# Layer 1's queries and keys laid out by residue, ALiBi by multiplication, and joined edge tiles

**Profiler page.** One profiled execution on the slowest core, in us unless ns is written; L12 is line 12 of the kernel. 1 busy time (PEld: TensorE's weight loads), 2 busy tenths in 40 slices (PEclk: granted clock), 3 DMA queues, 4 the chain that ended last, 5 costly groups with the idle time before them and its releaser, 6 DMA issues.

```text
span 4651.8 us, 70375 instructions; the slowest of 8 cores (4629.4 to 4651.8 us)
## 1 busy us (share of the span) xinstructions
PE 4243.6 (91%) x25248; PEld 2101.6 (45%) x25248; DVE 2203.0 (47%) x3395; ACT 1313.0 (28%) x2403; POOL 283.2 (6%) x494
## 2 busy tenths in 40 slices
PE   5788999999999997999967899999999999979998
PEld 2333444455555553444423334444545454534443
DVE  3654222555656566223356532326565656552234
ACT  3553011232222324100246530112322222241112
POOL 1000000100000000000010000001000000000000
PEclk9999999999999998999989999999999999979998
DMA  5012133111111112222330122130111111122211
GB/s 120 1 28 33 27 44 44 17 24 22 26 22 26 22 24 32 36 36 39 87 100 6 22 41 36 27 48 15 26 21 26 22 26 19 27 32 32 44 26 73
DMA packets 84972, 160.01 MB, mean 34 GB/s; under 512 B 8736, under 2 KB 8736, under 8 KB 84640
## 3 DMA queue, kind: packets, MB, share of 16 engines
q0 software_dynamic: 66816, 121.66, 18.0%
q1 hardware_dynamic: 17824, 33.84, 2.4%
HBM read 260.33 MB, written 16.78 MB: 60 GB/s over the span
## 4 chain that ended last, share of the span: by engine, by line
PE 82%; DVE 6%; ACT 5%; issue 5%; DMA 2%; ACTq 0%; DVEq 0%; POOL 0%; SPq 0%; POOLq 0%
PE ps L563 26%; PE ps L586 14%; PE ps L574 13%; PE ps L600 8%; PE ps L621 5%; PE ps L498 3%; PE ps L617 2%; PE ps L551 2%; PE ps L646 2%; PE ps L661 2%; DVE xT L819 2%; ACT PT L753 1%; PE ps L538 1%; PE ps L648 1%; PE ps L486 1%
## 5 line engine op out<-in xcount | busy, mean ns | idle before, releaser
L563 PE MATMUL ps<-A,RING 128*128 128x512 bf16 x5632 | 1242.9, 383 | 23.5 <-DVE A L831 16.6
L563 PEld LDWEIGHTS ps<-A,RING 128*128 128x128 bf16 x5632 | 554.0, 98 | 706.3 <-issue 55.2
L753 ACT ACTIVATE PT<-ps 128x512 bf16<-128x512 f32 (+3 forms) x864 | 400.9, 466 | 1284.1 <-PE ps L621 1269.8
L586 PE MATMUL ps<-A,RING 128*128 128x512 bf16 x3072 | 719.9, 388 | 39.6 <-DVE SCR L906 33.5
L884 DVE TENSOR_TENSOR SCR<-ps,PT 128x512 bf16<-128x512 f32 x352 | 243.3, 691 | 971.2 <-PE ps L563 971.2
L819 DVE TENSOR_TENSOR xT<-ps,xT 128x512 f32<-128x512 f32 x704 | 471.0, 688 | 392.8 <-PE ps L574 309.6
L574 PE MATMUL ps<-SCR 128*128 128x512 bf16 x2816 | 632.2, 384 | 0.0
L742 ACT ACTIVATE PT<-ps 128x512 bf16<-128x512 f32 x352 | 210.2, 597 | 1388.2 <-PE ps L563 1388.1
L586 PEld LDWEIGHTS ps<-A,RING 128*128 128x128 bf16 x3072 | 303.3, 100 | 429.6 <-issue 116.1
L574 PEld LDWEIGHTS ps<-SCR 128*128 128x128 bf16 x2816 | 278.0, 99 | 340.3 <-issue 34.5
L600 PEld LDWEIGHTS ps<-RING,A 128*128 128x128 bf16 x6144 | 394.0, 120 | 68.7 <-issue 48.5
(11 more groups left out here) (76 smaller groups left out, 3136.7 us busy)
## 6 DMA issues: line engine op xcount, KB each, us to landing
RING<-wts POOLq DMA_DIRECT2D x360, 256.0 KB, 4.3
SCR<-wts POOLq DMA_DIRECT2D x104, 256.0 KB, 8.8
xT<-xin SPq DMA_DIRECT2D x8, 2048.0 KB, 18.9
yout<-SCR SPq DMA_DIRECT2D x64, 256.0 KB, 2.5
SCR<-sink SPq DMA_DIRECT2D x1, 256.0 KB, 3.0
GAINS<-gains SPq DMA_DIRECT2D x1, 20.0 KB, 1.9
```

Of the source, the lines that this page charges most:

```text
L563: mm = nc.tensor.matmul(PS[b][:, :], P.slot_proj(n, kc), P.A[:, kc, tsl(tb)], start=(kc == 0), stop=(kc == 7))
L586: mm = nc.tensor.matmul(PS[b][:, :], P.slot_proj(n, kc), P.A[:, kc, tsl(tb)], start=(kc == 0), stop=(kc == 7))
L753: nc.scalar.activation(out=P.PT[:, q, :].rearrange("p (h n) -> p h n", h=2)[:, :, 0:N], in_=PS[b][:, :].rearrange("p (h n) -> p h n", h=2) ...
```

**Old kernel.**

| quantity | value |
|---|---|
| median of 3 runs (lowest, highest) | 4701.6 us (4645.08, 5001.12) |
| the profiled execution's own time | 4652.81 us |
| its span on the slowest core | 4651.8 us |
| spans of the 8 cores | 4629.4 to 4651.8 us |
| busy: TensorE, weight loads | 4243.6 us (91%), 2101.6 us (45%) |
| busy: VectorE, ScalarE, GpSimd | 2203.0 us (47%), 1313.0 us (28%), 283.2 us (6%) |
| chain of waits that ended last | PE 82%, DVE 6%, ACT 5%, issue 5%, DMA 2% |

**Reference program.**

```python
DILATED_GROUPS = ((128, 1), (512, 4), (2048, 16))
qkv = (h @ w_qkv).reshape(b, s, 3, 3, 16, 64)
for gi, (win, dil) in enumerate(DILATED_GROUPS):
    q, k, v = (to_residue(qkv[:, :, gi, n], dil) for n in range(3))   # positions r, r+dil, r+2*dil, ... become one sequence
    # inside a residue: |t - s| <= 64, scores q.k / 8 - slope[head] * dil * |t - s|
    o, lse = banded_attention(q, k, v, slopes, dil, win // (2 * dil), 64)
    outs.append(from_residue(o, b, dil)); lses.append(from_residue(lse, b, dil))
wts = softmax(stack(lses), axis=0)
out = einsum('gbsh,gbshd->bshd', wts, stack(outs)) @ w_out
```

**Modification.** Queries and keys are written to SBUF residue by residue: the copy out of PSUM reads in order and writes each residue to its own run of columns, so the score matmuls read both without a stride. The copies of the queries go from VectorE to ScalarE. The identity matmul with the ALiBi table is gone: ScalarE makes a table of exponentials for each item, and VectorE multiplies the exponential of the scores with it. Small tiles share one bank and one exponential: the edges of group 0, and pairs of tiles in group 2. The values are multiplied in one piece for each tile and head. The steps of all items form one flat list with the scores one tile ahead of the exponential and the values one tile behind it; the filler (projections in halves, then the output projection) is spread evenly over an item's tiles. The output projection's weights come after the next item's in the ring. The core of the diff:

```diff
 def tiles1(g, B):
+    L = T // GROUPS[g][1]
+    if g == 0:
+        lists = [[n for n in (4 * B - 1, 4 * B) if n >= 0], [4 * B + 1], [4 * B + 2], [n for n in (4 * B + 3, 4 * B + 4) if n < 16]]
+    elif g == 1:
+        lists = [[4 * B + m] for m in range(4)]
+    else:
+        lists = [[4 * B, 4 * B + 1], [4 * B + 2, 4 * B + 3]]
     out = []
+    for ns in lists:
+        tile, col = [], 0
+        for n in ns:
+            r = 128 * n // L
+            lo, hi = max(128 * n - 64, r * L, 512 * B), min(128 * n + 192, r * L + L, 512 * B + 512)
+            tile.append((n, lo, hi, col))
+            col += 2 * (hi - lo)
+        out.append(tile)
     return out
+def part1(row, part):
+    n, lo, hi, col = part
+    return row[:, col:col + 2 * (hi - lo)].rearrange("p (h n) -> p h n", h=2)
...
 def layer1(si):
+    flat = []
     for i, (j, g) in enumerate(ITEMS):
+        tiles = [(i, B, t) for B in range(4) for t in range(len(tiles1(g, B)))]
+        fill = project(i + 1) if i + 1 < len(ITEMS) else []
+        if g == 1 and j >= 2 and j % 2 == 0:
+            fill += outproj(j // 2 - 1)
+        share = spread(len(fill), len(tiles))
+        pre = finalize(j - 1) if g == 0 and j > 0 else []
+        for k, tile in enumerate(tiles):
+            flat.append((tile, pre[2 * k - 2:2 * k] if k > 0 else [], fill[slice(*share[k])]))
+    yield ("S1", si) + flat[0][0] + (0,)
+    for k in range(len(flat) + 1):
+        if k + 1 < len(flat):
+            yield ("S1", si) + flat[k + 1][0] + ((k + 1) % 2,)
+        if k < len(flat):
+            yield ("X1", si) + flat[k][0] + (k % 2,)
+            for st in chain(flat[k][1], flat[k][2]):
+                yield st
+        if k > 0:
+            i, B, t = flat[k - 1][0]
+            od = ((2, 3), (4, 5))[B % 2]
+            yield ("P1", si, i, B, t, od)
+            if t == len(tiles1(ITEMS[i][1], B)) - 1:
+                yield ("acc1", si, i, B, od)
...
+def residues(row, dil):
+    return row.rearrange("p (r s) -> p s r", r=dil)
+def in_order(row, dil):
+    return row.rearrange("p (s r) -> p s r", r=dil)
...
 # TensorE, scores
-            nc.tensor.matmul(ps[:, :, 0:N], P.ID[:, :], P.RDXY[:, i % 2, :, jlo:jlo + N], start=True, stop=False,
-                             skip_group_check=True)
-            nc.tensor.matmul(ps[:, :, 0:N], P.K1[:, i % 2, k0:k0 + dil * 127 + 1:dil],
-                             P.QXY[:, i % 2, :, q0:q0 + dil * (N - 1) + 1:dil], start=False, stop=True,
-                             skip_group_check=True).then_inc(*S["pe_s"].up((si, 1, i, B, t)))
+            for k, part in enumerate(tiles1(ITEMS[i][1], B)[t]):
+                n, lo, hi, col = part
+                mm = nc.tensor.matmul(part1(PS[b], part), P.K1[:, i % 2, 128 * n:128 * n + 128], P.QXY[:, i % 2, :, lo:hi],
+                                      start=(k == 0), stop=True, skip_group_check=True)
 # TensorE, values
-            for x, y in pieces:
...
+            for k, part in enumerate(tiles1(ITEMS[i][1], B)[t]):
+                n, lo, hi, col = part
+                for h in range(2):
+                    mm = nc.tensor.matmul(PS[od[h]][:, lo - 512 * B:hi - 512 * B], P.V1[:, i % 2, n, 64 * h:64 * h + 128],
+                                          part1(pt, part)[:, h], start=(t == 0 and k == 0), stop=True, skip_group_check=True)
 # ScalarE
+        elif kind == "tab1":
...
+            for h in range(2):
+                e1 = nc.scalar.activation(out=P.E1[:, i % 2, h, :], in_=P.D1[:, :], func=AF.Exp,
+                                          scale=GROUPS[g][1] * 2.0 ** (-(2 * j + h + 1) / 2.0))
+        elif kind == "q1" and st[4] == 1:
...
+            for h, rows in enumerate((slice(0, 64), slice(64, 128))):
+                q1 = nc.scalar.activation(out=residues(P.QXY[rows, i % 2, h, :], dil)[:, 512 // dil * tb:512 // dil * (tb + 1), :],
+                                          in_=in_order(PS[b][rows, :], dil), func=AF.Copy)
+            nc.scalar.activation(out=P.PT[:, q, 0:N], in_=PS[b][:, 0:N], func=AF.Exp,
                                  scale=0.125).then_inc(*S["act_p"].up((si, 1, i, B, t)))
 # VectorE
-            nc.vector.tensor_copy(out=P.QXY[0:64, i % 2, 0, tsl(tb)], in_=PS[b][0:64, :])
-            nc.vector.tensor_copy(out=P.QXY[64:128, i % 2, 1, tsl(tb)], in_=PS[b][64:128, :]).then_inc(*EV.up(st))
-            nc.vector.tensor_copy(out=P.K1[:, i % 2, tsl(tb)], in_=PS[b][:, :]).then_inc(*EV.up(st))
+            nc.vector.tensor_copy(out=residues(P.K1[:, i % 2, :], dil)[:, 512 // dil * tb:512 // dil * (tb + 1), :],
+                                  in_=in_order(PS[b][:, :], dil)).then_inc(*EV.up((kind, si, i, tb)))
+        elif kind == "X1":
...
+            for part in tiles1(ITEMS[i][1], B)[t]:
+                n, lo, hi, col = part
+                u = lo - (128 * n - 64)
+                pt = part1(P.PT[:, npt % 4, :], part)
+                mu = nc.vector.tensor_tensor(out=pt, in0=pt, in1=P.E1[:, i % 2, :, u:u + hi - lo], op=ALU.mult)
```

More of the change, by code:

```diff
@@ L34, in ring_units @@
     for i, (j, g) in enumerate(ITEMS):
+        if i + 1 < len(ITEMS):
+            ring += [("qkvb", ITEMS[i + 1][0], ITEMS[i + 1][1], s) for s in range(3)]
         if g == 1 and j >= 2 and j % 2 == 0:
             ring += [("ob", j - 2), ("ob", j - 1)]
-        if i + 1 < len(ITEMS):
-            ring += [("qkvb", ITEMS[i + 1][0], ITEMS[i + 1][1], s) for s in range(3)]
     ring += [("ob", 6), ("ob", 7)]
@@ L118, in tiles1, with width1 @@
 def tiles1(g, B):
-    dil = GROUPS[g][1]
-    L = T // dil
-    out = []
[L123 to L128, removed]
-    return out
+    L = T // GROUPS[g][1]
[5 more added lines that the diff above has]
+        lists = [[4 * B, 4 * B + 1], [4 * B + 2, 4 * B + 3]]
+    out = []
+    for ns in lists:
[6 more added lines that the diff above has]
+        out.append(tile)
+    return out
+def width1(tile):
+    n, lo, hi, col = tile[-1]
+    return col + 2 * (hi - lo)
+def part1(row, part):
+    n, lo, hi, col = part
+    return row[:, col:col + 2 * (hi - lo)].rearrange("p (h n) -> p h n", h=2)
 def chain(*gens):
@@ L262, in project @@
         j, g = ITEMS[i]
-        yield ("bias1", si, i)
+        out = [("tab1", si, i)]
         for tb in range(4):
-            yield ("q1", si, i, tb, pj.next())
-            yield ("k1", si, i, tb, pj.next())
+            for kind in ("q1", "k1"):
+                b = pj.next()
+                out += [(kind, si, i, tb, half, b) for half in range(2)]
         for n4 in range(4):
-            bank = pj.next()
-            for tt in range(4):
-                yield ("v1", si, i, 4 * n4 + tt, bank)
@@ L271, in project @@
-        yield ("pump", si * N_RING + UNIT["qkvb", j, g, 2] + 1, 3)
+            b = pj.next()
+            out += [("v1", si, i, 2 * n4 + half, b) for half in range(2)]
+        return out + [("pump", si * N_RING + UNIT["qkvb", j, g, 2] + 1, 3)]
     def finalize(j):
-        for tb in range(4):
-            yield ("fin1", si, j, tb)
-            yield ("fin1b", si, j, tb)
+        return [(kind, si, j, tb) for tb in range(4) for kind in ("fin1", "fin1b")]
     def outproj(quarter):
-        for tb in range(4):
-            for oc in range(8):
-                yield ("ob", si, quarter, tb, oc, pj.next())
@@ L282, in outproj @@
-        yield ("pump", si * N_RING + UNIT["ob", 2 * quarter + 1] + 1, 2)
-    first = list(project(0))
-    for st in chain(weave(first[:7], norm(si, 1, 3, 4)), first[7:]):
+        out = [("ob", si, quarter, tb, oc, pj.next()) for tb in range(4) for oc in range(8)]
+        return out + [("pump", si * N_RING + UNIT["ob", 2 * quarter + 1] + 1, 2)]
+    first = project(0)
+    for st in chain(weave(first[:13], norm(si, 1, 3, 4)), first[13:]):
         yield st
-    fin, out = None, None
-    ns, nod = 0, 0
+    flat = []
@@ L337, in layer1 @@
     pj = Turn([6, 7, 0, 1, 2, 3])
-    ob = list(outproj(3))
+    ob = outproj(3)
     for tb in range(4):
@@ L389 @@
     "act_sq", "act_rstd", "act_p", "act_silu", "act_lnexp", "act_set",
-    "dve_h", "dve_y", "dve_evac", "dve_p", "dve_prod", "dve_res", "dve_norm", "dve_acc", "dve_fin", "dve_bias", "pool_init",
+    "dve_h", "dve_y", "dve_evac", "dve_p", "dve_prod", "dve_res", "dve_norm", "dve_acc", "dve_fin", "act_q", "act_tab", "pool_init",
 )
@@ L409, in __init__ @@
         self.SCR = sb("SCR", [128, 30720], BF16)
-        self.RDXY = sb("RDXY", [128, 2, 2, 256], BF16)
+        self.E1 = sb("E1", [128, 2, 2, 256], BF16)
         self.RING = sb("RING", [128, NSLOT, 1024], BF16)
@@ L414, in __init__ @@
         self.SINKS = sb("SINKS", [128, 4, 128], BF16)
-        self.ID = sb("ID", [128, 128], BF16)
         self.ONES = sb("ONES", [128, 128], BF16)
@@ L440, in __init__ @@
         self.sink_f = SCR[:, 1024:2048].bitcast(F32)
-        self.io_id = own[:, 0:256].bitcast(I32)
         self.io_d1 = own[:, 256:768].bitcast(I32)
@@ L579, in pe_program @@
         elif kind in ("q1", "k1"):
-            _, si, i, tb, b = st
```

(149 more changed lines are left out.)

**After the run.** New time over old: 1.067, so slower.

The kernel became slower: 1.067 times the time before, 95% interval 1.062 to 1.072. It took 4952.4 and 4954.6 us; the kernel before lies at 4640.6 to 4673.7 us. In some executions of each kernel the cores of one die ran at a lower granted clock and took longer: the times given are those of executions without that, and the rows of the kernel after and of the experiments come from core 0, which was never among them (span 4953.6 us after, 4642.8 us before).

A forecast was written before the change was run, and what follows sets the result against it. The prediction took TensorE to bound layer 1's attention, about 1,860 us in all; 294 us leave it, some 30 us given back are returned in waits, and VectorE and ScalarE mostly stay below it: 4,350 us, range 4,260 to 4,480.

The forecast's parts named there:

- What leaves TensorE: Layer 1's attention: work removed from TensorE, the engine bounding the stage, summed to 294 us saved.
- identity matmuls: Matmuls bringing the ALiBi table on TensorE: 307,200 columns at 221 ns per 512 columns, 133 us saved.
- strided scores: Score matmuls reading queries by stride: 479 ns against 321 ns, 158 ns over 864, so 136 us saved.
- cut pieces: Value matmuls on TensorE: most of 2,048 pieces of 128 columns merge, saving roughly 25 us.
- crowded by residual adds on VectorE: Output projection: its residual adds crowd VectorE, which gives back perhaps 30 us.
- its scattered key writes may cost what the strided accumulation costs, 1082 ns for 690: Key copies on VectorE: scattered writes priced like the strided accumulation, some 50 us more.
- ScalarE gains 384 query copies, about 230 us at their former size: Query copies moved to ScalarE: 384 of them add about 230 us at their former size.
- both stay below TensorE: Loads of VectorE and ScalarE stay below TensorE's, except where the output projection's residual adds crowd VectorE.
- The way to the other side: Scattered two-byte writes cost four times plain ones, query copy pairs over 5 us: about 4,720 us; slower given 0.04.
- stalls of the two projection banks: Two projection banks cannot hide a query copy pair behind a 1.8 us chain: 32 items times four 3 us stalls.
- The lag of one tile more: Between scores and values: the deeper lag returns in waits about as much as the perhaps 30 us given back.

**Why the prediction was wrong.**

The prediction was 4,350 us, some 6% faster than the kernel before; the kernel became 6.7% slower, 4952.4 us against 4640.6. **Main cause: the copies that lay the queries out by residue read PSUM in order and write each two-byte element a whole residue away from the last, and such a copy takes 2.44 us on ScalarE instead of 0.59. The exponentials stand behind a pair of copies in ScalarE's order, so a pair holds them back for 4.9 us, and TensorE waits for them: 352 us ahead of the scores instead of 52. With the same layout written residue by residue, in runs, the kernel took 4387.5 us instead of 4952.4.**

- **What leaves TensorE** was put at 294 us: 133 for identity matmuls, 136 for strided scores, 25 for cut pieces. The size held. With the queries and keys written in runs, the table, score and value matmuls kept TensorE busy 378 us instead of 667, 289 less (overlapping matmuls counted once), and the kernel gained 253 us on 4640.6 us. With queries and keys written in position order and the scores reading them by stride again, it took 4512.8 us, 125 us more, for a forecast of 136. The output projection, crowded by residual adds on VectorE, waits 74 us instead of 59 (forecast: 30 more). What else is missing was not separated.
- **The step that failed** is the cost of the scattered copies: "its scattered key writes may cost what the strided accumulation costs, 1082 ns for 690", together with "ScalarE gains 384 query copies, about 230 us at their former size". Measured: 701 us for the queries instead of 230, and 358 us for the keys instead of 183 (133 before plus the forecast 50). The accumulation was a poor stand-in: it moves four-byte elements by 16 or 64 bytes, the new copies two-byte elements by 256 or 1,024. The waits went wrong with it: "both stay below TensorE" compared the engines' loads and did not ask what a long copy holds back.
- **A rule that bears on it.** The Trainium skill, Advanced Engine Details and Errata, section Memory Cachelines, gives SBUF lines of 16 bytes and says "Need at least two hits on a cacheline to absorb SRAM access latency". Both jumps leave the line with every element; the copy took 2.44 us scattered and 0.59 in runs, which agrees. But the section gives no size, and the accumulation, at steps of 16 and 64 bytes, leaves the line with every element too and took only 1082 ns. So the rule warns of a cost, and would not have shown that the stand-in was too cheap.
- **The way to the other side was named, too small and too unlikely.** The prediction allowed for a write four times as dear (it was 4.1 times) and put that at about 4,720 us (4,350 and 32 x 4 x 3 us are 4,734), with a chance of 0.04 for slower. It counted only stalls of the two projection banks. Those were there: the idle time before the projections rose by 91 us over the kernel written in runs. The larger part, 300 us, is the scores' wait for exponentials, which the sum left out because it set ScalarE's load against TensorE's as totals. ScalarE was busy 61% of the time in the fuller of two 116 us stretches of layer 1; what counts is which instruction stands behind which.
- **The lag of one tile more** between scores and values was to return about 30 us in waits. It helps only as far as the filler between two scores covers the hold. In a 17 us timeline of an item whose projections are copied by jumps, that filler took TensorE 1.0 to 2.1 us; a hold of 4.9 us is longer, and so is one of 2.5: with the copies written in runs and two idle copies put behind each pair, the kernel took 4547.8 us, 160 more than without them.
- **Where the time went.** Against the kernel written in runs, on core 0 and in TensorE's rows: 300 us more idle time before the scores, 91 before the projections; 123 us more busy time of the projections and 37 of scores and values. That is some 550 of the 567 us between the two spans. The added busy time can be put down to the clock. The projections are the same matmuls on the same data: a 512-column one had a mean of 423 ns instead of 384, while the granted clock in layer 1 was 0.88 to 0.93 instead of 0.97 to 0.99, a mixture of the levels 2.4 and 1.2 GHz. By the trace's record of that clock, 420 us of the busy time of projections, scores and values fell at the lower level, and 51 us in the kernel written in runs; at half the speed, 369 us more of it cost about 185 us (an estimate), which covers the 160. The engine stood idle 28 to 30 of each 116 us there, and in the kernel before, idle for 7, it had 0.99.
- **The keys were a side matter.** Against queries and keys both written in position order (4512.8 us), scattering the keys alone, on VectorE, cost 86 us, and the kernel stayed 1.1% faster than before; scattering the queries alone, on ScalarE, cost 445 us (4958.1 us). With both written in runs, four idle copies from a constant table behind each pair, which write nothing by jumps, held ScalarE as long and brought the loss back: 5034.2 us at 5.1 us a pair, with a mean of 433 ns for the same projections. So it is the time in the queue that hurts, not a disturbance of other engines' reads.

**What to carry to other kernels.**

When a copy changes a layout, let the write side run contiguously and put the stride on the PSUM read: the same 512 elements cost 0.59 us one way and 2.44 us the other. Before moving work to an engine with spare time, ask what stands behind it in that engine's order: here 474 us more ScalarE time, in 128 lumps of 3.7 us, cost 565 us (571 us where only the queries' copies were slow), though the engine was not full. A cost that the trace does not hold (a new stride, width or direction of access) should not be priced by the nearest row without asking in what they differ.

**What the runs showed of the hardware.**

- The price of a jumping two-byte write is about the same on both engines, (2437 - 590) / 512 = 3.6 ns more an element on ScalarE and (2427 - 690) / 512 = 3.4 ns on VectorE, by the median of each, and the same for jumps of 256 and 1,024 bytes. The accumulation, which reads and writes four-byte elements at steps of 16 and 64 bytes, took 1082 ns for 690, (1082 - 690) / 512 = 0.8 ns more. Whether the size of the element or the length of the jump makes the difference, no run separates.
- A strided read of PSUM cost nothing that shows: at steps of 16 and 64 bytes the query copies had a mean of 590 ns and the key copies 690, as when read in order.
- TensorE's strided read is dear already at a step of four elements (8 bytes). The 384-column scores, half of dilation 1 and half of dilation 4, had a mean of 422 ns strided and 331 in runs. Told apart by their order in the trace, the dilation 1 half had 341 and 333 ns, the dilation 4 half 503 and 329, 174 ns more. It is the queries' read: with the keys laid out by residue and the queries alone strided, the mean of all scores stays at 487 ns. The two rows, first strided, then in runs:

```profile
L619 PE MATMUL ps<-SCR 128*128 128x384 bf16 x256 | 108.0, 422 | 4.7 <-ACT PT L757 4.7
```

```profile
L626 PE MATMUL ps<-SCR 128*128 128x384 bf16 x256 | 84.8, 331 | 6.5 <-ACT PT L763 6.5
```

The Trainium skill, Advanced Engine Details and Errata, section Memory Cachelines, promises "full performance" where subsequent accesses hit the same 16-byte line, and asks for at least two hits a line; a step of 8 bytes has two. Here the matmul's read, 503 ns for 329, does not agree with it, and the measurement decides.
